# A hybrid decoder block on eight cores: x normed ahead of its modulation, dt's chain earlier, W_ada sums at their own steps

### What is the reference?

```python
mod = silu(c) @ w_ada + b_ada            # shift1, scale1, gate1, shift2, scale2, gate2
h = rms_norm(x, g_pre_mix) * (1 + scale1) + shift1
q_lat, kv_lat, k_rope, z, xbc, dt_raw, gate_a, gate_b = split_cols(h @ w_in)
attn = mla_attention(q_lat, kv_lat, k_rope, positions, g_q_lat, g_kv_lat, w_uq, w_ukv) @ w_o_attn
# mamba2: xbc = silu(causal_depthwise_conv(xbc)) -> xs, B, C;  dt = softplus(dt_raw + dt_bias)
#         chunked scan with decay exp(cumsum(dt * A)), skip, gate by silu(z), grouped rms_norm
ssm = mamba2_mixer(z, xbc, dt_raw, conv_w, conv_b, dt_bias, a_log, d_skip, g_ssm_out) @ w_o_ssm
merged = sigmoid(gate_a) * attn + sigmoid(gate_b) * ssm
x = x + gate1 * rms_norm(merged @ w_out, g_post_mix)
h2 = rms_norm(x, g_pre_mlp) * (1 + scale2) + shift2
x = x + gate2 * rms_norm(relu(h2 @ w_ff1)**2 @ w_ff2, g_post_mlp)
```

### What was edited?

The squares of x stay in eight separate tiles and are summed by eight matmuls whose stationary operand is a 128x128 matrix of ones, so that every partition gets the sums; ScalarE takes the root, VectorE the reciprocal. VectorE multiplies x by it without the gain; ScalarE applies scale and shift in one pass over x, GpSimd then masks three columns per seam in that float32 tile (before, in both parts of h), ScalarE rounds, and VectorE takes the rest. The first kv products no longer wait for `hlo`. `con` is loaded later, with `row`; the seam mask moves to `vec`, positions and frequencies share one small load. The step `kd` is cut into `kd`, `dts`, `kr` and `lat`, and the evacuations of kv are shared by ScalarE and VectorE. C's steps move from blocks 3 and 9 to 2 and 12, attention's steps to later blocks. The later 32 W_ada sums are called at their own step of `ORDER`, two per block from block 7, and no longer ahead of a split. Splits 8 and 9 fall to VectorE in place of GpSimd.

The diff, cut to its core:

```diff
@@ -119,6 +120,7 @@
 C_UNITS = KC // C_ROWS
 C_GROUPS = GROUPS // C_HALVES
 T_LATE = 1
+FIRST_ADA = 7
 Y_PARTS = ((0, 4), (4, 6), (6, GROUPS))
 Y_LAST = len(Y_PARTS) - 1
 PIECE = 2
...
@@ -144,22 +146,22 @@
 
 
 def steps():
-    order = [("crep",), ("rmsx",), ("rep_x",)]
+    order = [("crep",), ("rmsx",)]
     for c in range(KC):
         order += [("mod", c), ("kb", c)]
     order += [("kv",)]
 
     fill = sum([pieces(name, n) for name in ("z", "ga", "gb", "oa") for n in range(GEMMS[name])], [])
     adas = [("ada", m) for m in range(2 * KC, MODS)]
-    ahead = {0: [("pre",) + BLOCKS[HEAD]], 1: [("pre",) + BLOCKS[HEAD + 1]]}
-    links = {2: [("mm", "ql", 0, 0, 2), ("ev", "ql", 0), ("kd",)],
-             3: [("fold", "ql", 0), ("dt_own",)], 4: [("qrms",), ("dt_sum",)], 5: [("qrep",), ("lat_t",)],
-             6: [("uq",), ("seg",)], 7: [("uq_t",)], 8: [("uk",), ("qr_t",), ("kr_t",)], 9: [("sc",)]}
-    links |= {11 + kb: [("turn_p", kb)] for kb in range(TB)} | {15: [("pv",)], 16: [("uv",)]}
-    c_steps = {3: ("cc", 0), 9: ("cc", 1)}
+    ql = [("mm", "ql", 0, 0, 2), ("ev", "ql", 0)]
+    before = {0: [("pre",) + BLOCKS[HEAD], ("kd",)], 1: [("pre",) + BLOCKS[HEAD + 1]], 2: [("cc", 0), ("dts",)],
+              3: [("cc_t", 0), ("fold", "ql", 0)], 4: [("dt_sum",), ("seg",)], 5: [("kr",), ("lat",)], 6: [("lat_t",)],
+              7: [("uq",)], 8: [("uq_t",)], 9: [("uk",), ("qr_t",)], 10: [("kr_t",)], 11: [("sc",)], 12: [("cc", 1)], 13: [("cc_t", 1)]}
+    before |= {14 + kb: [("turn_p", kb)] for kb in range(TB)} | {18: [("pv",)], 19: [("uv",)]}
+    behind = {1: [("kvs",)], 2: ql + [("dt_own",)], 4: [("qrms",), ("cc_s", 0)], 5: [("qrep",)], 14: [("cc_s", 1)]}
     first_fill = 3
     spread = len(fill) - TAIL_FILL
-    later = [[] for _ in range(8)]
+    later = [[] for _ in range(10)]
     filled = 0
 
     def fill_in():
@@ -170,32 +172,29 @@
             later[0].append(("fold",) + step[1:3])
 
     for at, (kind, f) in enumerate(BLOCKS):
-        for _ in range(2 if adas and at >= HEAD else 0):
-            order += [adas.pop(0)] if adas else []
-        order += ahead.get(at, [])
         if at >= HEAD + 2:
             order.append(("pre", kind, f))
-        order += links.get(at, [])
+        order += before.get(at, [])
         later.append([])
         order += later.pop(0)
         order.append(("conv", kind, f))
-        later[T_LATE].append(("turn", kind, f))
-        if at in c_steps:
-            order.append(c_steps[at])
-            later[0].append(("cc_t", c_steps[at][1]))
-            later[1].append(("cc_s", c_steps[at][1]))
+        late = T_LATE + (at <= HEAD)
+        later[late - 1].append(("turn", kind, f))
+        if at >= FIRST_ADA:
+            order += [adas.pop(0) for _ in range(min(2, len(adas)))]
         if kind == "X" and f % 2 == 1:
-            for m, step in ((T_LATE + 1, "state"), (T_LATE + 2, "y"), (T_LATE + 4, "y_t")):
+            for m, step in ((late, "state"), (late + 1, "y"), (T_LATE + 3, "y_t")):
                 later[m].append((step, f // 2))
             for p, (_, last) in enumerate(Y_PARTS):
                 if f // 2 == last - 1:
-                    for m, step in ((T_LATE + 4, "y_gate"), (T_LATE + 5, "yrms"), (T_LATE + 6, "yrep")):
+                    for m, step in ((late + 3, "y_gate"), (late + 4, "yrms"), (late + 5, "yrep")):
                         later[m].append((step, p))
+        order += behind.get(at, [])
         while at >= first_fill and filled * (len(BLOCKS) - first_fill) < (at + 1 - first_fill) * spread:
             filled += 1
             fill_in()
         order.append(("silu", kind, f))
-    order.append(("mods",))
+    order += adas + [("mods",)]
     while any(later) or fill:
         later.append([])
         order += later.pop(0)
...
@@ -251,7 +250,7 @@
 HEAD_SPLITS = 2 * KV_UNITS
 
 
-LO_BY = ["dve" if _s < HEAD_SPLITS or STREAM[_u][0] == "C" else "pool" for _s, _u in enumerate(SPLITS)]
+LO_BY = ["dve" if _s < HEAD_SPLITS + 2 or STREAM[_u][0] == "C" else "pool" for _s, _u in enumerate(SPLITS)]
 LO_N = [LO_BY[:_s].count(_b) for _s, _b in enumerate(LO_BY)]
 
...
@@ -266,11 +265,6 @@
     return None
 
 
-def of_later_ada(u):
-
-    return STREAM[u][0] == "ada" and STREAM[u][1] >= 2 * KC
-
-
 LAND_STEPS = 4
 SPLIT_BY = []
 _last = -1
@@ -281,12 +275,14 @@
     _to = min(_last + RING - (C_UNITS if _s[0] == "cc" else 1), len(SPLITS) - 1)
 
 
-    while _to >= 0 and any(STREAM[_u][3] and UNIT_STEP[_u] + LAND_STEPS > _i and not of_later_ada(_u)
+    while _to >= 0 and any(STREAM[_u][3] and UNIT_STEP[_u] + LAND_STEPS > _i
                            for _u in range(max(0, SPLITS[_to] - RAW + 1))):
         _to -= 1
     _to = max(_to, _last)
     if _i < ORDER.index(("kv",)):
-        _to = {("kb", KC - 2): HEAD_SPLITS, ("kb", KC - 1): HEAD_SPLITS + 1}.get(_s, -1)
+        _to = HEAD_SPLITS if _s == ("kb", KC - 1) else -1
+    elif _s == ("kv",):
+        _to = HEAD_SPLITS + 1
     SPLIT_BY.append(max(_to, SPLIT_BY[-1] if SPLIT_BY else -1))
 
 
...
@@ -437,7 +442,6 @@
     probs = xt[:, 4:8, :]
     p_t = xt[:, 0:4, :]
     o_lat = xt[:, 4:6, :]
-    lat_sq = sqx[:, :, :].rearrange("p a (b n) -> p (a b) n", n=RANK)
     qr_part = tmp2[:, 4:6, :].rearrange("p a n -> p (a n)").rearrange("p (f n) -> p f n", n=HALF)
     rowmax = sb("rowmax", [P, 4])
     negmax = sb("negmax", [P, 4])
...
@@ -626,10 +635,11 @@
     def _(sp):
         for q in range(4):
             sp.dma_start(xt[:, 2 * q:2 * q + 2, :], a["xt"][:, 2 * q:2 * q + 2, :]).then_inc(x_in[q], 16)
-        sp.dma_start(con[:, :], a["con"]).then_inc(S["con_in"], 16)
+        sp.dma_start(vec[:, :], a["vec"]).then_inc(S["vec_in"], 16)
         for u, (what, n, part, plain) in enumerate(STREAM):
-            if u == RAW:
+            if u == RAW - 2:
                 sp.dma_start(row[:, :], a["row"]).then_inc(S["row_in"], 16)
+                sp.dma_start(con[:, :], a["con"]).then_inc(S["con_in"], 16)
             if u >= RAW:
                 v = u - RAW
                 if STREAM[v][3]:
...
@@ -678,17 +688,7 @@
                 out = free_a(pe, step)
                 for c in range(KC):
                     pe.wait_ge(S["sq_x"], c + 1)
-                    for tb in range(TB):
-                        ins = pe.matmul(out[:, tb:tb + 1], sqx[:, c % 2, tb * P:(tb + 1) * P], ones[:, 0:1],
-                                        start=c == 0 and tb == 0, stop=c == KC - 1, skip_group_check=True)
-                    ins.then_inc(S["sqx_used"] if c < KC - 1 else S["a_done"], 1)
-            elif kind == "rep_x":
-                out = free_a(pe, step)
-                pe.wait_ge(S["rstd_x"], 1)
-                pe.wait_ge(S["con_in"], 16)
-                for tb in range(TB):
-                    ins = pe.matmul(out[:, tb * P:(tb + 1) * P], lat_rstd[:, tb:tb + 1].broadcast_to([P, P]), ident,
-                                    start=True, stop=True)
+                    ins = pe.matmul(out[:, :], ones[:, :], x_sq[c], start=c == 0, stop=c == KC - 1)
                 ins.then_inc(S["a_done"], 1)
             elif kind in ("qrep", "yrep", "rrep"):
                 out = free_a(pe, step)
@@ -707,12 +707,16 @@
                 outs = [free_a(pe, ("kv",), 0), free_a(pe, ("kv",), 1), W[0], W[1]]
                 kv, sb_ = (SPLIT_AT[name, 0, c // KV_ROWS] for name in ("kv", "sb"))
                 lo_ready(pe, kv)
-                pe.wait_ge(S["h_edge"], c + 1)
+                pe.wait_ge(S["h_hi"], c + 1)
                 at_k = slice(c % KV_ROWS * KVD, (c % KV_ROWS + 1) * KVD)
-                for tb in range(TB):
-                    for n, (hx, wx) in enumerate(((hhi, whi), (hhi, wlo), (hlo, whi))):
-                        ins = pe.matmul(outs[tb][:, 0:KVD], hx[:, c, tb * P:(tb + 1) * P], wx[:, kv % RING, at_k],
-                                        start=c == 0 and n == 0, stop=c == KC - 1 and n == 2)
+                for tb in (2, 3, 0, 1):
+                    for n, wx in enumerate((whi, wlo)):
+                        pe.matmul(outs[tb][:, 0:KVD], hhi[:, c, tb * P:(tb + 1) * P], wx[:, kv % RING, at_k],
+                                  start=c == 0 and n == 0, stop=False)
+                pe.wait_ge(S["h_lo"], c + 1)
+                for tb in (2, 3, 0, 1):
+                    ins = pe.matmul(outs[tb][:, 0:KVD], hlo[:, c, tb * P:(tb + 1) * P], whi[:, kv % RING, at_k],
+                                    start=False, stop=c == KC - 1)
                     if c == KC - 1:
                         ins.then_inc(S["a_done" if tb < 2 else "kv_done"], 1)
                 lo_ready(pe, sb_)
...
@@ -965,18 +969,17 @@
                 split[0] += 1
 
         act.dma_start(c_row, a["c"]).then_inc(S["c_in"], 16)
-        act.dma_start(vec[:, :], a["vec"]).then_inc(S["small_in"], 16)
-        act.dma_start(pos[:, :], a["pos"]).then_inc(S["small_in"], 16)
+        act.dma_start(time[:, :], a["time"]).then_inc(S["time_in"], 16)
         for n in range(2):
             ps, free = a_ready(act, ("crep",), n)
```

(188 more changed lines are left out.)

37 lines of the change are left out of this document (22 added, 15 removed).

### Where does the old version spend its time?

One profiled execution on the slowest core, in us unless ns is written; L12 is line 12 of the kernel. 1 busy time (PEld: TensorE's weight loads), 2 busy tenths in 40 slices (PEclk: granted clock), 3 DMA queues, 4 the chain that ended last, 5 costly groups with the idle time before them and its releaser, 6 DMA issues.

```text
span 513.2 us, 5473 instructions; the slowest of 8 cores (500.7 to 513.2 us)
## 1 busy us (share of the span) xinstructions
PE 425.0 (83%) x1981; PEld 263.3 (51%) x1981; DVE 225.0 (44%) x471; ACT 138.0 (27%) x224; POOL 90.1 (18%) x68
## 2 busy tenths in 40 slices
PE   7859969491799999929999999999998579866763
PEld 5758857370646855717674776866532233211112
DVE  1499946696417457994534545336211210000002
ACT  3252353623235334431223243222100101100000
POOL 0112420142203001961101255001000000000000
PEclk9999998786679999978999999999999869999996
DMA  8999970729136890870690896433799999999990
GB/s 233 329 343 334 331 246 0 233 89 319 57 123 219 253 306 2 252 280 1 241 291 4 280 309 227 165 123 124 242 282 337 347 333 309 346 345 315 337 325 23
DMA packets 33148, 118.76 MB, mean 231 GB/s; under 512 B 3809, under 2 KB 4065, under 8 KB 33122
## 3 DMA queue, kind: packets, MB, share of 16 engines
q1 hardware_dynamic: 32832, 118.25, 69.1%
q10 hardware_dynamic: 290, 0.16, 0.2%
HBM read 118.14 MB, written 0.26 MB: 231 GB/s over the span
## 4 chain that ended last, share of the span: by engine, by line
PE 51%; issue 21%; DVE 12%; DMA 10%; ACT 3%; POOL 1%; SPq 0%; POOLq 0%; DVEq 0%; ACTq 0%
PE bank L733 18%; DMA raw<-in_w 10%; PE bank L811 9%; DVE raw L1161 5%; PE bank L770 3%; PE bank L682 3%; PE bank L744 3%; PE bank L763 2%; DVE wlo L546 2%; PE bank L912 1%; PE bank L927 1%; DVE xt L1215 1%; DVE h_parts L1223 1%; DVE cv L1239 1%; PE bank L784 1%
## 5 line engine op out<-in xcount | busy, mean ns | idle before, releaser
L733 PE MATMUL bank<-h_parts,whi 128*128 128x512 f32 x320 | 105.7, 413 | 3.5 <-ACT kvd L1051 3.5
L546 POOL TENSOR_TENSOR wlo<-raw,whi 128x1024 fp32r<-128x1024 f32 x20 | 60.2, 3016 | 134.0 <-ACT whi L541 133.8
L1161 DVE CUSTOM_DVE_ANT_0 raw<-raw,silu_c,vec 128x1024 f32<-128x1024 f32 x48 | 67.9, 1447 | 18.1 <-DMA raw<-in_w 18.1
L733 PEld LDWEIGHTS bank<-h_parts,whi 128*128 128x128 f32 x320 | 61.7, 198 | 26.0 <-issue 12.8
L733 PE MATMUL bank<-h_parts,wlo 128*128 128x512 f32 x160 | 64.5, 403 | 0.0
L1239 DVE SCALAR_TENSOR_TENSOR cv<-bank,vec,cv 128x255 f32<-128x255 f32 (+1 forms) x144 | 58.2, 471 | 14.2 <-ACT cv L1013 14.1
L811 PE MATMUL bank<-raw,xt 128*64 128x512 f32 x160 | 41.8, 614 | 17.1 <-DMA raw<-in_w 15.2
L541 ACT ACTIVATE whi<-raw 128x1024 fp32r<-128x1024 f32 (+1 forms) x36 | 36.3, 1024 | 58.2 <-DMA raw<-in_w 51.1
L1426 DVE COPY tmp<-bank 128x512 f32<-128x512 f32 x2 | 1.4, 692 | 97.0 <-PE bank L820 97.0
L1468 POOL TENSOR_TENSOR rstd<-ms,minus_half 64x1 f32<-64x1 f32 (+2 forms) x7 | 6.0, 855 | 167.8 <-DVE ms L1193 167.8
L811 PE MATMUL bank<-raw,tmp 128*64 128x512 f32 x128 | 31.7, 631 | 4.4 <-DMA raw<-in_w 2.6
(11 more groups left out here) (211 smaller groups left out, 527.7 us busy)
## 6 DMA issues: line engine op xcount, KB each, us to landing
raw<-in_w SPq DMA_DIRECT2D x217, 512.0 KB, 10.8
xt<-in_xt SPq DMA_DIRECT2D x4, 512.0 KB, 8.6
raw<-in_w SPq DMA_DIRECT2D x4, 352.0 KB, 14.4
con<-in_con SPq DMA_DIRECT2D x1, 492.5 KB, 11.5
out<-tmp SPq DMA_DIRECT2D x1, 256.0 KB, 2.1
row<-in_row SPq DMA_DIRECT2D x1, 160.0 KB, 16.8
vec<-in_vec ACTq DMA_DIRECT2D x1, 153.0 KB, 7.9
seg_e<-in_c ACTq DMA_DIRECT2D x1, 4.0 KB
```

Of the source, the lines that this page charges most:

```text
L546: eng.tensor_tensor(wlo[:, s % RING, 0:n], raw[:, SPLITS[s] % RAW, 0:n], whi[:, s % RING, 0:n].bitcast(F32), ALU.subtract).then_inc(S["w_l ...
L733: ins = pe.matmul(W[n % 2][:, :], wx[:, s % RING, cols], hx[:, k, :], start=k == 0 and m == 0, stop=k == KC - 1 and m == 2)
L1161: dve.tensor_tensor_reduce(w, w, silu_c[:, :], 1.0, vcol("b_ada", m), ALU.mult, ALU.add, mod[:, m:m + 1]).then_inc(S["ada_v"], 1)
```

### How fast was the old version?

| what | value |
|---|---|
| time, median of 3 runs | 517.19 us (515.32 to 519.27) |
| profiled execution, its own time | 515.01 us |
| its span on the slowest core | 513.2 us |
| PE busy | 425.0 us (83%) |
| DVE busy | 225.0 us (44%) |
| ACT busy | 138.0 us (27%) |
| POOL busy | 90.1 us (18%) |
| moved by DMA | 118.76 MB, mean 231 GB/s |
| chain that ended last | PE 51%, issue 21%, DVE 12%, DMA 10% |

### What happened to the run time?

New time over old: 1.0226, so slower.

The changed kernel takes 530.19 us, the median of four runs (526.78 to 538.61), beside 517.39 us for the kernel before on the same chip: a ratio of 1.0226, with a 95% interval from 1.0128 to 1.0325. It is 13 us slower, where 501 us had been forecast, between 489 and 512. On the chip of the first four experiments the kernel before itself took 515.96 to 552.61 us in 13 runs, some of its cores at a mean granted clock of 0.82 to 0.85, so those four are judged by their traces.

A forecast was written before the change was run, and what follows sets the result against it. The prediction took VectorE, with TensorE close behind, to bound the kernel up to about 72 us, and transfers from 372 us on. It summed 517 - 7 - 9 - 2 = 499 and took 501 us, between 489 and 512.

The forecast's parts named there:

- The head: Up to about 72 us: first product with the inverse norm 5 us earlier, loop 2 to 3 us shorter; 7 us counted.
- dt's chain: Between 90 and 103 us, TensorE busy for 6.53 of 13 us: an earlier start takes 2 us of idle time.
- The sums in place: Behind the head: W_ada sums two per block from the eighth block save 9 of 22 us of TensorE stalls.
- The other side: In the loop: inline sums hold up convolutions when units land late, reciprocal slow; 523 us; 0.07 for slower by over 1%.
- The end: From 372 us on: transfers set the pace at 321 GB/s, DMA share 0.98, and it keeps its length.

The follow-up runs named there:

- the first four experiments: Changed kernel: W_ada sums pulled ahead of splits, 537.06 us; steps from fifth block ahead of matmuls, 534.72; both, 541.19; kernel before, later sums at own steps, 519.21.

### Why was the prediction wrong?

**The main cause.** The later W_ada sums were put behind each block's convolution, at their own steps, and that place costs the time. The number that shows it: with the two sums of a block moved from behind the convolution to ahead of the block's matmuls, and nothing else, the changed kernel goes from 537.5 to 518.4 us (ratios to the kernel before of 1.037 and 0.993, each on its own chip; 1.023 where the change was first measured). Conversely, the kernel before with the sums in place ahead took 519.2 us, on a chip where the kernel before took 516 to 553 us, and with the sums in place behind the convolution 552.3 us, on a chip where it took 520 us (ratio 1.063). ScalarE's wait for landings was 33.3 us in the former and 107.2 us in the latter.

The traces show the way: a sum frees a transfer buffer, the units issued then take 6.6 to 12.4 us to land, ScalarE waits for a landing ahead of its next eviction, the convolution waits for the eviction, and the next sums stand behind the convolution. This ring of waits also runs with the sums ahead of the matmuls, but its rounds are shorter (12 to 13 us in place of 14 to 17), and landings take 42 us of the chain in the middle in place of 74 us. So the place decides how long and how often the ring binds, not whether it exists.

**The head: right.** 7 us were forecast and 6.5 us came (the end of the head, the loop over the eight blocks of x, moved from 72.5 to 66.0 us). The eight wide products took 9.76 us, inside the 8 to 15 us estimated, and the first product with the inverse norm started at 21.91 us where 21 us had been said. From 26.87 us on the chain runs through TensorE's products at 4.7 us a block; that TensorE, at 4.9 us a block, would cap this gain had been said too. On other chips the changed kernel's head ended at 68 to 72 us, with granted clocks of 0.81 in it. The reciprocal of a full 128x512 tile took 3.36 us against 0.69 us for a product of that size. The Trainium skill, "VectorE: DVE Perf Modes" (section "Walkthrough: the 8-slice pipeline in each mode"), describes the reciprocal as an iterative divide with a repeat count of 8. By that one would expect it to be slower than a plain product, and the trace agrees.

**dt's chain: right in sign, counted too low.** 2 us were counted for starting dt's chain earlier. In the first 45 us behind the head, where this chain lies, TensorE's idle time fell from 10.6 to 4.2 us. In the kernel before with the W_ada part of the change alone it was 13.2 us there, so the fall comes from the rest of the change, in which C's, dt's and attention's steps move together; what dt's share of it is, no run shows. From 90 to 103 us, the stretch that the count was made from, it fell from 6.5 to 1.2 us, but the head's end has moved and the stretch no longer holds the same work (49 products before, 41 after).

**The sums in place: the step that failed.** The prediction counted 9 us of gain, half of 22 us of stalls in which VectorE's small steps had stood behind sums whose units had not landed. That reading of the stalls was sound: VectorE's wait for units went from 18.1 to 0.6 us, and in the kernel before, sums in place at the old place cut TensorE's idle time between the head and the last block of X (the middle) from 36.2 us to 18.4 and 20.1 us. There the gain was even of the size counted: on one chip, the cores at a granted clock of 0.94 or more spanned 494.4 us (median) in place of 503.2 us. The error was to price only who waits for a sum, and to treat the place of the sums as free. A sum is also what releases a buffer of the transfer ring. The issuing queue's waits for sums went from 23.0 to 193.4 us, ScalarE's wait for landings from 51.1 to 90.2 us, and the middle grew by 23.2 us where it was to shrink by 11: 11.3 us more of idle TensorE, and 11.9 us more of busy time for nearly the same work.

**The clock's share.** Behind one such wait, after 4.2 us with 0.08 us of work, TensorE was busy for 4.9 of the next 8.6 us at a granted clock of 0.50, its 1.2 GHz level. Between 240 and 270 us the kernel before had 29.43 us of work at a granted clock of 1.00; the changed one had 18.66 us at 0.72. The Trainium skill, "TensorE: Matmul & The Clock Gate" (section "HAM oscillation — how this bites in real kernels"), tells of a loop whose wait for DMA lets the clock fall in every round, so that each round begins cold. The trace agrees with it in this round. Half of the loss in the middle is added busy time, and the prediction had no term for it. How much of these 11.9 us is the clock is not shown: the mean clocks of the middle, 0.91 and 0.89, give an estimate of 5.5 us.

**The other side.** The way to a slower kernel that was named, at 523 us, had convolutions held up by sums that wait for late units. The convolutions were held up, but not by that: VectorE waited 0.6 us for units in all. ScalarE did the waiting, for units that the sums' buffers had kept from being issued. A slower kernel was given 0.07, too little for a rewrite of what releases the transfer buffers.

**The end: right.** It lasts 160.8 us before and 162.3 us after.

**What stays open.** Moving the sums changes three things at once: VectorE's order, the order of the units in the stream, and the steps at which ScalarE takes its splits. The runs show what the place costs, not the share of each. In the changed kernel, sums pulled ahead of the splits together with the old place left 37.4 us of idle time, while either alone left about 20 us. That pair is the W_ada part of the kernel before, which had 36.2 us, and VectorE's waits for units are back with it (25.1 us, against 18.1 us before); that they make the whole difference is not shown. An earlier start (fifth block in place of eighth) gained 9 us in the changed kernel, but in the kernel before, behind the convolution, it gained nothing (552.3 against 544.9 us on two chips, ratios of 1.063 and 1.054 whose intervals overlap).

### What carries over to other kernels?

An instruction that frees a buffer of a transfer ring has a second price besides its own length: ask what stands ahead of it in its engine's order, and whether that waits, over any engine, for the transfer that it releases. Where the path closes and its round is longer than TensorE's work in it, TensorE stands still in every round, and here its clock fell on top. Look at the issuing queue's own waits before such a step is moved, and at whom it waits for: that VectorE's sums held the buffers (23 us before, 193 us after) stood in the queue's rows, while ScalarE's rows named only the transfer.

### What did the runs show of the hardware?

On one of the chips a third granted clock, 0.81, appeared for long stretches, and not on all cores of a die at once. Two cores of one die in the same execution of the changed kernel with its sums pulled ahead of the splits, first core 5, then core 6:

```profile
205.00:235.00 30.00, 27.35 (x127) 19.44 (x125) 25.88 (x42) 9.66 (x14) 9.46 (x4) 1.00 0.44 141
```

```profile
205.00:235.00 30.00, 30.00 (x114) 20.29 (x113) 24.33 (x37) 9.76 (x14) 9.53 (x4) 0.81 0.33 97
```

The Trainium skill, "TensorE: Matmul & The Clock Gate" (the note on the peak-current limiter in the section "Seeing it yourself"), has a limiter that takes a whole die to 13/16 of the clock once three of its cores run dense matmuls. The level agrees; the measurement, with one core of the die at 1.00 and another at 0.81 over the same stretch, decides on its reach. The lower clock lengthens busy time and leaves idle time nearly as it is: in the kernel before with its sums in place, the middle of a core at 0.84 lasted 282.0 us with 18.4 us idle, and that of a core at 0.96 lasted 255.8 us with 20.1 us idle.
